# Mamba-2 and short-convolution decoder layer on eight cores: GpSimd's decay of the state waits for VectorE's next decay input

**Profile.** The page is one execution under the profiler, slowest core; times in us unless marked ns, Lnnn a source line. Parts: engine busy times, 40 slices in busy tenths (PEclk is TensorE's granted clock), DMA queues, the critical chain, the costliest instruction groups (busy, mean ns, idle before and its releaser), DMA issues.

```text
span 1118.4 us, 18852 instructions; the slowest of 8 cores (1109.7 to 1118.5 us)
## 1 busy us (share of the span) xinstructions
PE 1009.2 (90%) x6082; PEld 483.1 (43%) x6082; DVE 743.7 (66%) x893; ACT 588.6 (53%) x1100; POOL 177.1 (16%) x278
## 2 busy tenths in 40 slices
PE   3579976998889898999999599999999999999997
PEld 1345542444444343444444244444444444444443
DVE  3668996979788798747997566555556655322224
ACT  4639874575766757445663465555555555211111
POOL 3421100121221212202222201111111110000001
PEclk9789988999999999999999799999999999999999
DMA  9635400113223323469896333333333331233322
GB/s 241 154 52 83 67 2 2 32 21 49 39 44 67 66 49 57 80 141 325 291 313 232 80 86 57 57 57 57 58 57 57 57 57 29 98 116 113 114 97 77
DMA packets 55430, 104.46 MB, mean 93 GB/s; under 512 B 22855, under 2 KB 24887, under 8 KB 55303
## 3 DMA queue, kind: packets, MB, share of 16 engines
q1 hardware_dynamic: 39351, 72.29, 21.4%
q0 software_dynamic: 15984, 30.97, 17.8%
HBM read 103.47 MB, written 26.99 MB: 117 GB/s over the span
## 4 chain that ended last, share of the span: by engine, by line
PE 72%; DVE 10%; issue 6%; ACT 5%; DMA 4%; POOL 1%; DVEq 0%; SPq 0%; ACTq 0%; POOLq 0%
PE Fa L908 4%; PE Fb L908 4%; PE Fe L908 3%; PE Fd L908 3%; PE Fh L908 3%; PE Fc L908 3%; PE Fg L908 3%; PE Ff L908 3%; PE Rb L908 3%; PE Rd L908 3%; PE Rc L908 3%; PE Ra L908 3%; PE Fg L1307 2%; PE Fd L1307 2%; PE Fe L1307 2%
## 5 line engine op out<-in xcount | busy, mean ns | idle before, releaser
L1707 DVE SCALAR_TENSOR_TENSOR p5acca<-p5rawa,c_cwf,p5acca 128x512 f32<-128x512 f32 x60 | 45.1, 751 | 47.8 <-ACT p5acca L1330 44.3
L1707 DVE SCALAR_TENSOR_TENSOR p5accc<-p5rawc,c_cwf,p5accc 128x512 f32<-128x512 f32 x58 | 43.6, 751 | 41.7 <-ACT p5accc L1330 38.7
L1707 DVE SCALAR_TENSOR_TENSOR p5accb<-p5rawb,c_cwf,p5accb 128x512 f32<-128x512 f32 x58 | 43.6, 751 | 40.3 <-ACT p5accb L1330 37.3
L1330 ACT ACT_TABLE_LOAD x35 | 44.9, 1283 | 11.3 <-DMA p1xa<-xp 4.7
L771 POOL TENSOR_SCALAR rs<-ss 128x2 f32<-128x2 f32 (+1 forms) x17 | 7.0, 413 | 272.9 <-ACT yn L1330 272.8
L1330 ACT ACTIVATE p6ja<-p6ya 128x1024 bf16<-128x1024 f32 (+1 forms) x9 | 9.5, 1056 | 69.6 <-DVE p6ya L1704 69.6
L1330 ACT ACTIVATE p6jb<-p6yb 128x1024 bf16<-128x1024 f32 x8 | 8.5, 1057 | 62.6 <-DVE p6yb L1704 62.6
L1330 ACT ACTIVATE yn<-t 128x512 bf16<-128x512 f32 x32 | 19.8, 621 | 35.9 <-DVE t L1701 35.9
L1707 DVE SCALAR_TENSOR_TENSOR p2accc<-p2rawc,c_cwx,p2accc 128x2048 f32<-128x2048 f32 x12 | 28.2, 2349 | 9.9 <-ACT p2accc L1330 9.1
L1707 DVE SCALAR_TENSOR_TENSOR accb<-ub,c_cws,accb 128x512 f32<-128x512 f32 x32 | 32.0, 1001 | 3.8 <-ACT accb L1330 2.2
L1707 DVE SCALAR_TENSOR_TENSOR acca<-ua,c_cws,acca 128x512 f32<-128x512 f32 x32 | 32.3, 1009 | 1.7
(11 more groups left out here) (780 smaller groups left out, 2673.6 us busy)
## 6 DMA issues: line engine op xcount, KB each, us to landing
wd<-w_down_t POOLq DMA_DIRECT2D x22, 256.0 KB, 5.8
ssm_s<-oba SPq DMA_DIRECT2D x8, 512.0 KB, 5.5
ssm_s<-obb SPq DMA_DIRECT2D x8, 512.0 KB, 5.0
y_p<-p6oa SPq DMA_DIRECT2D x8, 512.0 KB, 2.9
y_p<-p6ob SPq DMA_DIRECT2D x8, 512.0 KB, 2.9
wo_fa<-w_out_t SPq DMA_DIRECT2D x6, 512.0 KB, 3.8
p4xa<-xp SPq DMA_DIRECT2D x6, 512.0 KB, 5.9
x_d<-p4ya SPq DMA_DIRECT2D x6, 512.0 KB, 4.4
```

The lines of the kernel that those rows point to most:

```text
L1330: e.activation(out=out, in_=in_, func=func, **kw).then_inc(sem, 1)
L1707: e.scalar_tensor_tensor(out=out, in0=in0, scalar=scalar, in1=in1, op0=ALU.mult, op1=op1).then_inc(sem, 1)
```

**Starting point.**

| | us |
|---|---|
| median of 3 runs | 1121.91 (1121.38 to 1145.89) |
| the profiled execution | 1119.76 |
| its span on the slowest core | 1118.4 (all cores 1109.7 to 1118.5) |
| TensorE busy | 1009.2 (90%) |
| VectorE busy | 743.7 (66%) |
| ScalarE busy | 588.6 (53%) |
| GpSimd busy | 177.1 (16%) |
| of it the decay of the state, 15 times | 30.9, mean 2.057 each |

**Task.**

```python
a_cum = jnp.cumsum(da, axis=2)
decay = jnp.exp(jnp.where(mask, seg, -inf))          # seg[l,s] = a_cum[l] - a_cum[s]
cb = einsum('bclgn,bcsgn->bclsg', cc, bc)
y_diag = einsum('bclsg,bclsgr,bcsgrp->bclgrp', cb, decay, xd)
states = einsum('bcsgn,bcsgr,bcsgrp->bcgrpn', bc, decay_s, xd)
chunk_decay = jnp.exp(a_cum[:, :, -1])
def step(h, inp):
    st, dec = inp
    return dec[..., None, None] * h + st, h          # the state is decayed, then the chunk's sum is added
y_off = einsum('bclgn,bcgrpn,bclgr->bclgrp', cc, h_prev, exp(a_cum))
y = (y_diag + y_off + d * x) * silu(z); y = rms_norm per group
```

**Modification.** GpSimd's `decay_state(c)` gets one wait more, ahead of the same instruction. For chunks 1 to 13 it waits until VectorE has written the decay input of chunk c+2, which VectorE does in the middle of the same round. For chunks 14 and 15, for which there is no such input, it waits for VectorE's x times decay of chunk c. No computation, tile or order on any engine is changed.

```diff
     def decay_state(c):
         e.wait_ge(s.v_hT, 2 * c)
         if c < NCH:
             e.wait_ge(s.a_hTb, c)
+        if c + 2 < NCH:
+            e.wait_ge(s.v_rhi, c + 3)
+        else:
+            e.wait_ge(s.v_xdd, c + 1)
         e.tensor_tensor(out=heads(b.hT[:]), in0=heads(b.hT[:]), in1=per_head(c, 1), op=ALU.mult).then_inc(s.l_hT, 1)
```

**Forecast.** The loop's rounds were taken as set mostly by TensorE, with short waits for ScalarE or VectorE. Five groups of rounds at 0.25 + 1.0 us give a 6 us gain: 1116 us, range 1109.5 to 1121.

**Outcome.** The kernel needs nearly the same time, 0.46% less.

With the change the kernel takes 1117.14 us (median) against 1122.57 us for the kernel before in the same session: ratio 0.9954, 95% interval 0.9939 to 0.997. That is 5.2 us less (3.4 to 6.8). A second session gave 0.9956 (0.9942 to 0.997). The medians include runs in which the cores of a die ran at a lower clock, while every ratio, and every gain worked out from one, compares undisturbed runs alone.

The account below looks back on a forecast made before the run.

Parts of the forecast that it names:

- The decay collides with the taps and loses 1.45 us for each pair: At the start of a loop round, GpSimd's decay beside VectorE's two taps makes the pair take 3.05 us, not 1.60.
- The upper bound of 13.9 us: Most the change could gain: VectorE time lost over the loop, 48 taps taking 52.3 us instead of 38.4.
- Beside products that read PSUM and one SBUF tensor it costs nothing, and is done in time: Held decay runs from about 308 to 310, ends 2 us before the state sum needs it, and adds no new wait.
- VectorE runs nearly without a gap in the loop: In the sequence loop, about 206 to 475 us, VectorE is almost always busy, so its losses partly reach TensorE.
- Ahead of a round with two units, 0 to 0.5 us comes back for each collision: Two-unit round followed by another: VectorE soon waits for ScalarE's exponentials anyway and TensorE is full; gain 0 to 0.5 us.
- Ahead of a one-unit round, 0.7 to 1.4 us comes back: Round before a one-unit round: the 1.45 us loss carries on through VectorE's queue to TensorE; gain 0.7 to 1.4 us.
- The lost time reaches TensorE where it waits 1.18 us for the state sum: Before a one-unit round, VectorE's 1.45 us delay carries on until TensorE waits 1.18 us for the state sum.
- The other side: the decay stretches into the gated product: Decay blocks PSUM-reading products or reaches the gated product: 15 rounds at 0.3 to 0.5 us, about 1128 us; slower by over 2%: 0.01.

**Why the prediction was right.**

The outcome. 1116 us was forecast, against a measured 1117.14, and a gain of 6 us against one of 5.2 us (3.4 to 6.8). The collision and its price were right; the path by which the lost time reaches TensorE was not.

The cause is shown. In the kernel before, GpSimd's decay of the state, which reads SBUF, ran in ten of fifteen rounds beside a pair of VectorE's taps (the multiply-adds of the short convolution), which read two SBUF tensors each; the pair took 3.05 to 3.78 us instead of 1.60. When ten pairs of spare VectorE instructions of 1.5 us were put at the same place in the changed kernel, with no collision at all, it took 0.9995 of the time before (0.9984 to 1.0007): the gain is the VectorE time no longer lost there. When the decay was held but put beside the other taps of the round, those of its first unit, the time rose to 1.0113 of that before, so that holding it is not in itself the gain. When nearly all of the decay was left out, it was 0.9959, no better than the change.

Point by point:

- *The decay collides with the taps and loses 1.45 us for each pair.* Right, and on the low side: six of the ten pairs lost 1.45 us, the other four 1.76 to 2.18. The mean of a tap fell from 1060 and 1097 ns to 748 ns. The upper bound of 13.9 us was low as well: it went by 0.80 us for a tap, half of an undisturbed pair, where the tap itself takes 0.748, and by a somewhat shorter stretch. The time freed is 16.5 us over 203 to 476 us.
- *Beside products that read PSUM and one SBUF tensor it costs nothing, and is done in time.* Right. In the kernel after it takes 1.90 us each time, the products of the state's part beside it keep their 0.68 us, and in the round looked at it ends 2.1 us before the state sum, with 2 us forecast. The Trainium skill, SBUF — State Buffer, section "Who interferes with whom", says that a VectorE instruction with two SBUF inputs contends with a GpSimd instruction that reads SBUF, and that one with at most one SBUF input does not, outside the two-port modes. The traces agree on both: 1.60 becomes 3.05 us with two inputs, 0.68 us stays with one.
- *VectorE runs nearly without a gap in the loop.* Wrong. In the kernel before it was busy 232.4 of the 273 us from 203 to 476 us, with 8.6 us of waiting for ScalarE's exponentials alone. Time freed ahead of such a wait can be taken up in it, and of the 16.5 us freed only about 5 came back.
- *Ahead of a round with two units, 0 to 0.5 us comes back for each collision.* Right. With the wait kept only there the kernel gained 1.6 us (0.4 to 2.6) for five waits, 0.3 us each. Much of the rest is taken up where VectorE waits for ScalarE's exponentials: that wait grew from 8.6 to 13.2 us in this kernel, and to 17.9 us with the whole change.
- *Ahead of a one-unit round, 0.7 to 1.4 us comes back.* Right. With the wait kept only there the gain was 5.2 us (3.7 to 6.6), 1.0 us each, and the ratio, 0.9954, was that of the whole change. The two kinds add up to 6.8 us where the whole change gained 4.9 us beside them; the intervals are too wide to say whether the terms may be added.
- *The lost time reaches TensorE where it waits 1.18 us for the state sum.* Wrong: the step that failed. That wait is the same with the change, and so is the sum of such waits, 6.2 and 6.3 us. The time came back one station earlier and on another engine. VectorE's late taps made its next product of the short convolution (u) late; ScalarE needs that product for the first tap, which stands in its queue ahead of a table load and the two z gates (zs); TensorE's next projection needs the bank that a z gate reads. The kernel before has this chain in one round:

```profile
315.37 3.05 DVE L1707 SCALAR_TENSOR_TENSOR accb<-ub,c_cws,accb 128x512 f32<-128x512 f32 x2
...
319.88 0.68 DVE L1701 TENSOR_TENSOR ua<-Rb,ua 128x512 f32<-128x512 f32 x1
...
320.77 0.72 ACT L1330 ACTIVATE acca<-ua,c_cws 128x512 f32<-128x512 f32 x1 [0.42 <-DVE ua L1701]
...
322.80 0.60 ACT L1330 ACTIVATE zs<-Rc 128x512 bf16<-128x512 f32 x1
...
323.65 1.89 PE L908 MATMUL Rc<-xnT,wrbb 128*128 128x512 bf16 x8 [0.75 <-ACT zs L1330]
```

and the kernel after has it so, with the wait for the state sum as large as ever:

```profile
318.28 0.73 ACT L1334 ACTIVATE acca<-ua,c_cws 128x512 f32<-128x512 f32 x1
...
320.39 0.60 ACT L1334 ACTIVATE zs<-Rc 128x512 bf16<-128x512 f32 x1
...
321.24 1.89 PE L912 MATMUL Rc<-xnT,wrbb 128*128 128x512 bf16 x8 [0.40 <-ACT zs L1334]
...
328.69 1.67 PE L912 MATMUL Rd<-xnT,wrba 128*128 128x512 bf16 x7 [1.18 <-DVE hT L1708]
```

In all, TensorE's wait for the z gates fell from 11.0 to 5.6 us, 5.4 us, which is about the gain. The other runs bear this out. That wait was 10.8 us with the spare instructions in place of the collisions, 8.9 us with the decay held only ahead of rounds with two units, 6.4 us with it held only ahead of rounds with one, and 5.7 us with nearly all of the decay left out. The kernels in which it is longer are the slower ones (0.9995, 0.9986, 0.9954 and 0.9959 of the time before). In all of them the wait for the state sum stayed at 6.0 to 6.3 us. The size was right for a partly wrong reason: the 1.18 us wait was taken for the place where the loss lands, but it is there with the loss and without it. Why it has that length was not looked into.
- *The other side: the decay stretches into the gated product.* It did not happen. That product stayed at 1.23 us, the products that read PSUM at 0.68, and leaving out nearly all of the decay gained no more.

**What to carry to other kernels.**

When an instruction of two engines takes about twice its usual time in some rounds only, look at what runs beside it on the other engine, and move the one that has slack to neighbours of another kind; a wait on a semaphore already there is enough. Of the time freed count only what gets past the next wait of the engine: here 16.5 us freed on VectorE became 5 us, and its waiting for the exponentials grew by 9.3 us. To find where it lands, follow the first instruction of another engine that waits for the delayed one and then that engine's whole queue, rather than the nearest wait that TensorE shows.

**What the runs showed of the hardware.**

Of two instructions that met, one ran at about its usual length and the other stood still for most of that time. A pair of taps that took 1.60 us alone took 3.05 us in six rounds, with the decay at 2.12 to 2.35 us instead of 1.90, and 3.36 to 3.78 us in four, with the decay at 1.92 to 1.94 us. The same held for bf16 (1.21 us became 2.95 us, with the decay at 1.93).

The start times do not say which of the two stands still. In the collision at 350.28 us the second tap starts at 351.12, the decay 0.44 us later; yet the tap takes 2.93 us instead of 0.75 and the decay keeps 1.94. In the collision at 297.47 us the first tap keeps its 0.74 us, the decay, 0.38 us behind it, takes 2.12, and the second tap 2.20. What decides it was not found.

The clock granted to TensorE fell at the end of single rounds with one unit, and not of the same ones in the kernels before and after. Ahead of each fall the engine had stood idle twice, about 1.2 us for the state sum and 1.7 to 2.3 us for the exponentials; the one-unit rounds in which it did not fall had the same idle times. In the kernel after (columns: length, busy us of PE, PEld, DVE, ACT, POOL with counts, granted clock, DMA share, GB/s):

```profile
280.00:290.00 10.00, 10.00 (x68) 4.74 (x67) 8.28 (x10) 5.23 (x8) 1.90 (x1) 0.83 0.14 28
```

and in the kernel before:

```profile
330.00:340.00 10.00, 7.62 (x49) 3.53 (x50) 5.89 (x10) 8.99 (x14) 3.53 (x3) 0.83 0.14 27
```

A share of 0.83 is a stretch partly at the lower of the two levels, 1.2 GHz instead of 2.4; a projection in it takes 2.99 or 3.12 us instead of 1.89, and from the share a fall costs at most about (1 - 0.83) x 10 = 1.7 us, an estimate. Such falls shift time between rounds from kernel to kernel, so the gain of a single round in one trace is not to be trusted to a microsecond. On this core the loop of the kernel before has three of them and that of the kernel after two. That is not the gain: the kernel with the spare instructions also has two, and took as long as the kernel before. How much of the 5.2 us the third fall carries, up to that 1.7 us, was not measured.
